# Layer norm's channel sums as four 128x32 column strips, and a projection set behind the convolution

## The edit

Each `st` token now works two groups at a time with four matmuls of 128x32, one for each quarter of the array's columns and of one bank's partitions: sums of the even groups, sums of the odd groups, squares of the even, squares of the odd. After the last one ScalarE copies the bank to SBUF, and two fp32 matmuls with a matrix SEL of zeros and ones add the two partial sums and spread them over the 128 partitions. The mean is then scaled on VectorE, where ScalarE did it. In the order, m7 moves from between d13 and p6 to behind p7, and a0 and a1 from ahead of t7 to behind it.

```diff
+    SEL = alloc("SEL", [128, 128], F32)
...
-                     "d12 t5 d13 m7 p6 d14 t6 d15 p7 a0 a1 t7 X8 X9 L0 a2 l0 a3 l1 l2 a4 o0 a5 l3 l4 a6 a7 l5 l6 "
+                     "d12 t5 d13 p6 d14 t6 d15 p7 m7 t7 a0 X8 X9 L0 a1 a2 l0 a3 l1 l2 a4 o0 a5 l3 l4 a6 a7 l5 l6 "
...
# TensorE
                     elif what == "st":
                         if i == 0:
-                            bs = bank(mean_a, p)
-                            bq = bank(var_v, "var", p)
-                            held.update((bs, bq))
+                            bs = bank(lsum_a, p)
+                            held.add(bs)
...
-                        for g in (2 * i, 2 * i + 1):
-                            w.wait_ge(*conv_a.at(p, g))
-                            ins = e.matmul(PSB[bs][:, 0:ncol], lhsT=OB, rhs=UP[:, g, 0:ncol], start=(g == 0), stop=(g == 31))
-                            if g == 31:
-                                ins.then_inc(*mm.up("sum", p))
-                            w.wait_ge(*sq_a.at("c", p, i))
-                            ins = e.matmul(PSB[bq][:, 0:ncol], lhsT=OB, rhs=SQC[:, i % 2, g % 2, 0:ncol], start=(g == 0), stop=(g == 31))
+                        w.wait_ge(*conv_a.at(p, 2 * i + 1))
+                        w.wait_ge(*sq_a.at("c", p, i))
+                        for q, src in enumerate((UP[:, 2 * i, 0:ncol], UP[:, 2 * i + 1, 0:ncol], SQC[:, i % 2, 0, 0:ncol], SQC[:, i % 2, 1, 0:ncol])):
+                            ins = e.matmul(PSB[bs][32 * q:32 * q + 32, 0:ncol], lhsT=OB[:, 32 * q:32 * q + 32], rhs=src, start=(i == 0), stop=(i == 15))
                         ins.then_inc(*sqmm.up("c", p, i))
...
+                    elif what == "lnstat":
+                        w.wait_ge(*sel_in.at())
+                        w.wait_ge(*lsum_a.at(p))
+                        for which, name in enumerate(("sum", "sumsq")):
+                            b = bank(mean_v if which == 0 else var_v, *((p,) if which == 0 else ("var", p)))
+                            counts.bank[(name, p)] = b
+                            e.matmul(PSB[b][:, 0:ncol], lhsT=SEL[64 * which:64 * which + 64, :], rhs=STAT[counts.bank.get(("lstat", p), 0)][64 * which:64 * which + 64, 0:ncol], start=True, stop=True).then_inc(*mm.up(name, p))
...
# ScalarE
+                    elif what == "st" and i == 15:
...
+                        w.wait_ge(*sqmm.at("c", p, 15))
+                        e.activation(out=STAT[n % 3][:, 0:ncol], in_=PSB[counts.bank.get(("lsum", p), 0)][:, 0:ncol], func=AF.Copy).then_inc(*lsum_a.up(p))
...
                     elif what == "lnstat":
-                        w.wait_ge(*mm.at("sum", p))
-                        e.activation(out=mean, in_=PSB[counts.bank.get(("sum", p), 0)][:, 0:ncol], func=AF.Identity, scale=1.0 / D).then_inc(*mean_a.up(p))
...
# VectorE
                     elif what == "lnstat":
-                        (n1, meanb), (n2, rstdb) = stat(), stat()
+                        (n0, _), (n1, meanb), (n2, rstdb) = stat(), stat(), stat()
...
-                        w.wait_ge(*mean_a.at(p))
+                        w.wait_ge(*lsum_a.at(p))
+                        w.wait_ge(*mm.at("sum", p))
+                        e.tensor_scalar(out=mean, in0=PSB[counts.bank.get(("sum", p), 0)][:, 0:ncol], scalar1=1.0 / D, scalar2=None, op0=ALU.mult).then_inc(*mean_v.up(p))
...
-                        w.wait_ge(*sqmm.at("c", p, 15))
+                        w.wait_ge(*mm.at("sumsq", p))
...
# the DMA queue of SyncE, once
+                if p == 0:
+                    e.dma_start(out=SEL, in_=dram["sel"]).then_inc(*sel_in.up())
...
# host
+    sel = np.zeros((128, 128), f32)
+    for q in range(4):
+        for s in range(4):
+            sel[32 * q + s, s::4] = 1.0
```

More of the change, by code:

```diff
@@ L279, in build @@
         mod_a, mod_v = sig("mod_a"), sig("mod_v")
-        sq_a, rstd_a, mean_a, var_v = sig("sq_a"), sig("rstd_a"), sig("mean_a"), sig("var_v")
+        sq_a, rstd_a, var_v = sig("sq_a"), sig("rstd_a"), sig("var_v")
         h_v, tmp_v, x_v = sig("h_v"), sig("tmp_v"), sig("x_v")
@@ L287, in build @@
         norm_v, h_a = sig("norm_v"), sig("h_a")
+        sel_in = sig("sel_in", 16)
+        lsum_a, mean_v = sig("lsum_a"), sig("mean_v")
         csn_p, mgb_a, old_a, uh_a = sig("csn_p"), sig("mgb_a"), sig("old_a"), sig("uh_a")
@@ L625, in pe_program @@
                         if i == 0:
-                            bs = bank(mean_a, p)
-                            bq = bank(var_v, "var", p)
-                            held.update((bs, bq))
-                            counts.bank[("sum", p)] = bs
-                            counts.bank[("sumsq", p)] = bq
-                            w.wait_ge(*idn_in.at())
-                        for g in (2 * i, 2 * i + 1):
-                            w.wait_ge(*conv_a.at(p, g))
-                            ins = e.matmul(PSB[bs][:, 0:ncol], lhsT=OB, rhs=UP[:, g, 0:ncol], start=(g == 0), stop=(g == 31))
-                            if g == 31:
-                                ins.then_inc(*mm.up("sum", p))
-                            w.wait_ge(*sq_a.at("c", p, i))
-                            ins = e.matmul(PSB[bq][:, 0:ncol], lhsT=OB, rhs=SQC[:, i % 2, g % 2, 0:ncol], start=(g == 0), stop=(g == 31))
+                            bs = bank(lsum_a, p)
+                            held.add(bs)
+                            counts.bank[("lsum", p)] = bs
+                            w.wait_ge(*idn_in.at())
+                        w.wait_ge(*conv_a.at(p, 2 * i + 1))
+                        w.wait_ge(*sq_a.at("c", p, i))
+                        for q, src in enumerate((UP[:, 2 * i, 0:ncol], UP[:, 2 * i + 1, 0:ncol], SQC[:, i % 2, 0, 0:ncol], SQC[:, i % 2, 1, 0:ncol])):
+                            ins = e.matmul(PSB[bs][32 * q:32 * q + 32, 0:ncol], lhsT=OB[:, 32 * q:32 * q + 32], rhs=src, start=(i == 0), stop=(i == 15))
                         ins.then_inc(*sqmm.up("c", p, i))
                         if i == 15:
-                            held.difference_update((bs, bq))
+                            held.remove(bs)
+                    elif what == "lnstat":
[5 more added lines that the diff above has]
+                            e.matmul(PSB[b][:, 0:ncol], lhsT=SEL[64 * which:64 * which + 64, :], rhs=STAT[counts.bank.get(("lstat", p), 0)][64 * which:64 * which + 64, 0:ncol], start=True, stop=True).then_inc(*mm.up(name, p))
                     elif what == "mgb":
@@ L902, in act_program @@
                             adaln(24 + i)
-                    elif what == "lnstat":
+                    elif what == "st" and i == 15:
                         n = state["stat"]
-                        state["stat"] += 2
+                        state["stat"] += 3
                         ring_free(w, "stat", n, 3)
                         ring_free(w, "stat", n + 1, 3)
+                        ring_free(w, "stat", n + 2, 3)
+                        counts.bank[("lstat", p)] = n % 3
                         w.wait_ge(*conv4_v.at(p, 9, tiles[-1].idx))
-                        mean, rstd = STAT[n % 3][:, 0:ncol], STAT[(n + 1) % 3][:, 0:ncol]
-                        w.wait_ge(*mm.at("sum", p))
-                        e.activation(out=mean, in_=PSB[counts.bank.get(("sum", p), 0)][:, 0:ncol], func=AF.Identity, scale=1.0 / D).then_inc(*mean_a.up(p))
+                        w.wait_ge(*sqmm.at("c", p, 15))
+                        e.activation(out=STAT[n % 3][:, 0:ncol], in_=PSB[counts.bank.get(("lsum", p), 0)][:, 0:ncol], func=AF.Copy).then_inc(*lsum_a.up(p))
+                        rstd = STAT[(n + 2) % 3][:, 0:ncol]
+                    elif what == "lnstat":
                         w.wait_ge(*var_v.at("var", p))
@@ L1213, in dve_program @@
                     elif what == "lnstat":
-                        (n1, meanb), (n2, rstdb) = stat(), stat()
+                        (n0, _), (n1, meanb), (n2, rstdb) = stat(), stat(), stat()
                         mean, rstd = meanb[:, 0:ncol], rstdb[:, 0:ncol]
-                        w.wait_ge(*mean_a.at(p))
+                        w.wait_ge(*lsum_a.at(p))
+                        w.wait_ge(*mm.at("sum", p))
+                        e.tensor_scalar(out=mean, in0=PSB[counts.bank.get(("sum", p), 0)][:, 0:ncol], scalar1=1.0 / D, scalar2=None, op0=ALU.mult).then_inc(*mean_v.up(p))
+                        w.wait_ge(*mean_v.at(p))
                         e.tensor_tensor(out=rstd, in0=mean, in1=mean, op=ALU.mult).then_inc(*var_v.up("m2", p))
                         w.wait_ge(*var_v.at("m2", p))
-                        w.wait_ge(*sqmm.at("c", p, 15))
+                        w.wait_ge(*mm.at("sumsq", p))
                         e.scalar_tensor_tensor(out=rstd, in0=PSB[counts.bank.get(("sumsq", p), 0)][:, 0:ncol], scalar=1.0 / D, in1=rstd, op0=ALU.mult, op1=ALU.subtract).then_inc(*var_v.up("var", p))
@@ L1230, in dve_program @@
                         if i == 15:
+                            counts.bank[("stat", n0)] = ("ln_v", ("x", p, 15))
```

(3 more changed lines are left out.)

## What the kernel has to compute

```python
u = conf_v * jax.nn.sigmoid(conf_g)
u, new_conf_buf = _causal_dwconv(conf_buf, u, p["w_conf_dw"], p["b_conf_dw"])   # width 31
u = jax.nn.silu(_layernorm(u, p["g_conf_ln"], p["b_conf_ln"]))
y_a = u @ p["w_conf_out"]
# branch B: depthwise conv, gates, linear scan, * gelu(rnn_gate), @ w_rnn_out -> y_b
merged = jax.nn.sigmoid(mg_a) * y_a + jax.nn.sigmoid(mg_b) * y_b
x = x + gate1 * (merged @ p["w_out"])
# then the feed-forward part and the last RMS norm
```

## Where the time went without the edit

| what | value |
|---|---|
| time, two runs | 1350.38 and 1582.77 us |
| the profiled execution's own time | 1349.59 us |
| its span, slowest core | 1348.0 us |
| spans of the eight cores | 1344.1 to 1348.0 us |
| granted TensorE clock, all cores | 0.986 to 0.991 |
| TensorE busy | 1258.0 us, 93% |
| VectorE busy | 985.0 us, 73% |
| ScalarE busy | 836.4 us, 62% |
| chain that ended last, TensorE's share | 84% |

### Profiler output for the unedited kernel

How to read it: one execution, slowest core, us unless ns; L and a number is a source line. 1 busy time by engine, 2 the same in 40 slices (tenths; PEclk the granted TensorE clock), 3 DMA queues, 4 the chain that set the end, 5 groups by cost and what they waited for, 6 DMA issues and landing times.

```text
span 1348.0 us, 26942 instructions; the slowest of 8 cores (1344.1 to 1348.0 us)
## 1 busy us (share of the span) xinstructions
PE 1258.0 (93%) x8486; PEld 632.9 (47%) x8620; DVE 985.0 (73%) x1381; ACT 836.4 (62%) x1431; POOL 371.2 (28%) x769
## 2 busy tenths in 40 slices
PE   2599999989999989999999999999999999999996
PEld 1245555655555445455554444455544444444442
DVE  1167797766595789879668777878767569968685
ACT  4548577776403968567675676778850487656462
POOL 3132122113311156446231322211121124434230
PEclk9889999999999999999999999999999999999998
DMA  9769567558989344564433775445388544645543
GB/s 186 158 78 134 80 84 99 80 84 116 191 171 209 80 72 69 80 126 71 64 56 49 167 146 98 77 73 88 53 142 173 92 72 63 97 76 79 79 79 125
DMA packets 111208, 138.78 MB, mean 103 GB/s; under 512 B 27472, under 2 KB 56160, under 8 KB 111072
## 3 DMA queue, kind: packets, MB, share of 16 engines
q0 software_dynamic: 66752, 99.81, 49.5%
q1 hardware_dynamic: 44320, 37.24, 9.7%
HBM read 213.88 MB, written 12.32 MB: 168 GB/s over the span
## 4 chain that ended last, share of the span: by engine, by line
PE 84%; DVE 5%; issue 4%; ACT 4%; DMA 2%; POOL 0%; DVEq 0%; ACTq 0%; POOLq 0%
PE psb L425 38%; PE psb L679 24%; PE psb L481 7%; PE psb L659 5%; PE psb L603 3%; DMA WB<-w_ada 2%; PE psb L620 2%; PE psb L546 2%; PE psb L450 2%; ACT H L760 1%; DVE TB L1284 1%; DVE X L1092 1%; DVE TB L1286 1%; PE psb L435 0%; PE psb L634 0%
## 5 line engine op out<-in xcount | busy, mean ns | idle before, releaser
L679 PE MATMUL psb<-H,WB 128*128 128x512 bf16 (+1 forms) x1884 | 359.5, 347 | 11.1 <-ACT TB L961 5.1
L425 PE MATMUL psb<-H,WB 128*128 128x512 bf16 (+1 forms) x1853 | 353.0, 348 | 4.8 <-issue 1.8
L679 PEld LDWEIGHTS psb<-H,WB 128*128 128x128 bf16 x1920 | 172.5, 98 | 193.7 <-issue 14.8
L425 PEld LDWEIGHTS psb<-H,WB 128*128 128x128 bf16 x1896 | 170.1, 98 | 181.7 <-issue 5.8
L953 ACT ACTIVATE UPB<-psb 128x512 bf16<-128x512 f32 (+1 forms) x240 | 130.6, 544 | 114.4 <-PE psb L679 113.9
L1284 DVE SCALAR_TENSOR_TENSOR TB<-UPB,PV,TB 128x1024 f32<-128x1024 bf16 (+2 forms) x160 | 142.8, 893 | 60.7 <-ACT TB L961 57.6
L961 ACT ACTIVATE TB<-psb,PV 128x512 f32<-128x512 f32 (+1 forms) x240 | 174.6, 730 | 0.0
L1286 DVE SCALAR_TENSOR_TENSOR TB<-UPB,PV,TB 128x1024 f32<-128x1024 bf16 (+2 forms) x160 | 143.9, 899 | 16.7
L1381 POOL DMA_DIRECT2D WB<-w_in x104 | 56.1, 540 | 257.7 <-PE psb L425 119.4
L1087 DVE SCALAR_TENSOR_TENSOR X<-psb,MOD,X 128x512 f32<-128x512 f32 x128 | 91.8, 746 | 45.3 <-PE psb L481 42.7
L425 PE MATMUL psb<-GV,WB 128*128 128x512 bf16 (+1 forms) x626 | 121.3, 346 | 1.1 <-issue 0.3
(11 more groups left out here) (148 smaller groups left out, 1717.1 us busy)
## 6 DMA issues: line engine op xcount, KB each, us to landing
WB<-w_in POOLq DMA_DIRECT2D x104, 256.0 KB, 5.1
WB<-w_up POOLq DMA_DIRECT2D x96, 256.0 KB, 4.5
X<-xT SPq DMA_DIRECT2D x48, 256.0 KB, 5.4
WB<-w_ada POOLq DMA_DIRECT2D x48, 256.0 KB, 6.8
WB<-w_dn POOLq DMA_DIRECT2D x48, 256.0 KB, 4.4
yT<-X SPq DMA_DIRECT2D x32, 256.0 KB, 2.5
WB<-w_ro POOLq DMA_DIRECT2D x32, 160.0 KB, 4.4
UP<-US SPq DMA_DIRECT2D x64, 64.0 KB, 4.0
```

The lines of the kernel that those rows point to most:

```text
L425: ins = e.matmul(PSB[b][:, 0:ct.cn], lhsT=wt[:, k, :], rhs=rhs(k, ct), start=(k == 0), stop=(k == kc - 1))
L679: ins = e.matmul(PSB[b][:, 0:ct.cn], lhsT=wt[:, k, :], rhs=hr(k, ct), start=(k == 0), stop=(k == 7))
```

## On the chip

Change in run time: +0.35%.

The changed kernel takes 1.0035 times the kernel before (95% interval 1.0024 to 1.0046), about 4.7 us more: slower, though within 2%. The profiled execution took 1352.81 us, at a span of 1351.3 us. Predicted were 1344.5 us, by a gain. Executions in which some cores ran at a lower granted clock are left out of the ratios, and only cores whose granted clock is 0.978 or more go into the means and medians over cores.

What follows compares the result with a forecast made beforehand. The prediction took TensorE, busy for 93% of the span, to bound the kernel. Its terms, 10.7 - 2 - 2.5 - 1.5, gave a gain of about 4.7 us: from 1349.6 us to 1344.5 us, range 1337 to 1353 us.

Steps and rivals of the forecast that it cites:

- TensorE bounds this part: Whole kernel: TensorE is busy for 93% of the span, so what is taken off it should come off the end.
- four strips run side by side: In the sums, four 128x32 matmuls overlap: 0.13 us a set, about 4.3 us for 32 sets, 10.7 us saved.
- The fp32 matmuls: Completing the sums: four fp32 matmuls, put at 0.5 us each, add 2 us.
- The changes of array shape: At each of 16 sums, changing the array's shape costs 0.15 us, 2.5 us in all.
- they may wait about 1 us for ScalarE's evictions, in each pass: Moved gate projection leaves one convolution pair ahead of the next sums, which may wait about 1 us in each pass.
- the other half of the move earns nothing: Completing the statistics earlier gains nothing, as TensorE has projections to do meanwhile.
- The way named for the other side: Strips, each fed by all 128 partitions, run one after another: nothing saved, additions stay, about 1355 us, slower within 2%.

## Looking back

### Why the prediction was wrong

The main cause of the measured 4.7 us: with the last merge gate B projection moved away from between two convolution pairs (d13 and d14), TensorE reaches the next sums before ScalarE has evicted and squared the pairs d12 and d13. It waits 3.7 us in the second pass and 1.2 us in the first (means of the cores), and in the second pass its clock falls behind the wait, which costs a further 2 us. That is more than the strips save. Moving that projection alone, with the old full-width sums, made the kernel 1.0045 times as long (1.002 to 1.0069). With the strips kept, the projections put back and the completion set one projection later, it took 0.9995 times the time (0.9985 to 1.0005): the loss is gone, but a gain of the kernel can't be seen either.

Point by point:

- **That TensorE bounds this part, so that what leaves it leaves the end**: right only in part. In the last-named kernel, the eight steps of sums (t) of the second pass, counted from the start of the matmul ahead of each to the start of the one behind it, take 5.1 us where they took 9.0 us (core 1): 3.9 us are saved. But the stretch (from the pass's first convolution matmul to its first output projection matmul) got only 1.9 us shorter on its three fastest cores, 130.7 us against 132.6 us. The fp32 matmuls take back 0.7 us, and waits 1.2 us, of them 1.0 us for VectorE: the wait for the convolution weights of the pair d10 grew from 0.85 to 1.83 us. TensorE seems to arrive earlier while VectorE does not. On the five other cores the clock falls behind that wait, for 1.5 to 1.7 us more, so the mean is 131.7 us.
- **That four strips run side by side**: right. A set of four takes 0.12 us, where 0.13 us was put. The Trainium skill, "TensorEngine Tiling (Array Packing)", section "Tiling Modes", lists 128x32 as four tiles that operate independently; the trace agrees, with 0.12 us for a set of four against 0.11 us for one full-width matmul before.
- **The fp32 matmuls, put at 2 us**: 1.46 us measured, 0.70 us in the second pass and 0.76 us in the first.
- **The changes of array shape, put at 2.5 us for both passes**: the size was right, the reading behind it was not. In the second pass 64 matmuls at 0.11 us gave way to 16 sets at 0.12 us, which is 5.1 us, and 3.9 us were saved, so the changes cost about 1.2 us there. But the 0.16 us of idle time behind the convolution, from which it was read, was no change of shape: the row has 15 of 16 matmuls, and the same place on cores 0 and 1 has all 16 and no idle time. The 15.7 us of "issue" in 30 gaps, taken as the convolution's own, counted the gaps between weight loads too; before the convolution matmuls themselves there are 3.7 us, in 7 gaps.
- **The step that failed: "they may wait about 1 us for ScalarE's evictions, in each pass".** The wait was 3.7 us in the second pass and 1.2 us in the first, and the fall of the clock behind it was not in the sum at all. (The sum also took 1.5 us for it, where 1 us in each of two passes is 2 us, and 1349.6 less 4.7 is 1344.9 us, not 1344.5 us.) I had seen the place but priced it from the evictions of one pair. I did not look at when ScalarE starts them: it is 3.2 us behind there, with a table load of 1.28 us and two square roots of 2.0 us. The 3.4 to 3.6 us of projection had covered just that. With the roots moved behind d13's evictions the wait before these sums fell from 3.7 to 0.75 us in the second pass, on all cores, which shows the backlog as the cause; the roots then made the following sums wait 1.21 us. With filler matmuls in the wait, the stretch shrank from 136.7 to 134.7 us: that is the clock's share.
- **That the other half of the move earns nothing**: wrong too. It does not make the kernel faster than before, but with the strips something like it is needed. With every projection in its old place, the two merge gate A projections ahead of the last sums, the fp32 matmuls waited 3.24 us: ScalarE's copy stood behind the evictions of those projections, which waited for VectorE. The clock fell to half, and the kernel took 1.0035 times as long (1.0021 to 1.0049). The change pulled the last sums ahead of those projections and so kept the copy off TensorE's path, but it paid with the wait of the earlier sums.
- **The way named for the other side**, strips that run one after another, did not happen; the kernel became slower by another way.

How the numbers add up: in the second pass 3.7 us of waiting for squares, about 2 us of clock behind it, 0.7 us of fp32 matmuls, 1.0 us more for d10's weights and a fall of the clock behind that wait on three of eight cores (0.6 us in the mean) make 8.0 us; less 3.9 us saved, that is the 4.1 us by which the stretch grew, from 132.6 to 136.7 us. In the profiled executions the last matmul comes 2.7 us later in the mean of the cores: the second stretch 4.1 us longer, the first 0.9 us shorter, and the rest differs by -0.6 us, which was not followed up. The median span of a core is 3.0 us longer (1349.4 us in the executions of the changed kernel, 1346.4 us in those of the kernel before), and the time, which counts the slowest core, 4.7 us. The stretch was the same on all cores before (132.6 us), and differs by 1.4 us after, as the clock falls at different moments; that this adds to the maximum is read from spans, and was not tested.

| what was changed | time over before | stretch, mean us | waits of TensorE there, mean us | cores of 8 whose clock falls there |
|---|---|---|---|---|
| nothing | 1 | 132.6 | 1.8 | 0 |
| the whole change | 1.0035 (1.0024 to 1.0046) | 136.7 | 6.9, of them 3.7 for squares | 8 |
| the projection moved alone | 1.0045 (1.002 to 1.0069) | 136.3 | 4.3 | 6 |
| strips alone, old order | 1.0035 (1.0021 to 1.0049) | 136.3 | 6.5, of them 3.3 for the copy | 8 |
| strips, old order, completion one projection later | 0.9995 (0.9985 to 1.0005) | 131.7 | 3.2 | 5 |

What stays open: in the first pass the strips left 0.4 us of their gain in that last kernel, 163.1 us against 163.5 us. Its bank wait of 2.26 us and the fp32 matmuls account for 3.0 us of it. The clock falls within this stretch on six of its cores, and on three of the kernel before, which is another 0.9 us in the mean. "Issue" gaps within the convolution's matmuls grew from 4.1 to 5.1 us in the mean, and what they wait for was not tested. The tested change with the one projection alone put back was not run.

### What to carry to other kernels

A projection between a producer and its consumer is a cover: before moving it, read from the timeline when the evicting engine really begins, backlog and table loads included, and not only how long its evictions take. Then add what the clock costs behind any new gap of TensorE. And where an engine is saved work in a stretch in which it already waits now and then for another, only a part of the saving is left: here 3.9 us off TensorE, of which the completion takes 0.7 us back, made the stretch 0.2 to 1.9 us shorter, by whether the clock fell behind the one wait that grew.

### What the runs showed of the hardware

- Four 128x32 column strips, each with its own 128-partition moving operand and its own quarter of one bank's partitions, start 0.12 us after the four before them (256 columns).
- An fp32 matmul of 64x128 by 256 columns is recorded as two, and two of them take 0.70 us at full clock; at the lowered clock 1.23 us.
- The granted clock fell to 0.50 in the 5 us behind a wait of 3.24 us, and 48 matmuls then took 12.96 us in place of 10.52 us. Over 5 us behind two waits of 2.50 and 1.21 us it was 0.72. When TensorE worked on useless matmuls through the same time it stayed at 1.00. Behind a wait of 1.83 us it fell on five of eight cores in one execution, and those took 132.1 to 132.4 us for a stretch that the other three did in 130.7 us; the same kernel and the same wait had either outcome. The Trainium skill, "TensorE: Matmul & The Clock Gate", in its part 1 on the clock gate, tells of two levels, 1.2 and 2.4 GHz, the lower one after idleness; the 0.50 and 1.00 here agree.
